# Experts' down products two chunks behind the up products and across experts, in a decode step with top-2-of-8 experts

### What is the reference?

```python
def _swiglu(x, wg, wu, wd):
    return (jax.nn.silu(x @ wg) * (x @ wu)) @ wd

def _moe(x, router, router_b, wg, wu, wd):
    xt = x.reshape(B * L, D)
    logits = (xt @ router).astype(F32) + router_b
    top_v, top_i = lax.top_k(logits, TOP_K)
    top_w = jax.nn.softmax(top_v, axis=-1)
    gate = jnp.sum(jax.nn.one_hot(top_i, N_EXPERTS, dtype=F32) * top_w[..., None], axis=1)
    y = jnp.zeros((B * L, D), F32)
    for e in range(N_EXPERTS):
        y = y + gate[:, e:e + 1] * _swiglu(xt, wg[e], wu[e], wd[e])
    return y.astype(x.dtype).reshape(B, L, D)
...
        x = _layer_norm(DN_ALPHA * x + f, p['ln2_g'][l], p['ln2_b'][l])
```

### What was edited?

- The order of the blocks is made anew. Two chunks of up products are done before the loop; a step c (2 to 12) does both up blocks of chunk c (for c = 11 and 12: chunks 0 and 1 of the next expert) and then the down block of chunk c-2. The transpose of chunk c-1 stands just before that down block. The last round has an order of its own, without up blocks for a next expert. Loads, rounding and splitting of weights follow the same order.
- The scattering of an expert is done in steps 3 to 6 of the next, its gathering in steps 8 to 10 of the one before.
- The sum of an expert is no longer copied in F32: ScalarE multiplies it with the gate of each slot (GSLOT, a maximum over the gated, turned placement) and rounds it to YEH, VectorE takes the rest as YEL, and the scatter multiplies both with a 0/1 placement PLT, two F32R matmuls in place of an F32 one.

```diff
+def chunk_steps(u, last):
+    for c in range(2, FC + 2):
+        x = next_chunk(u, c)
+        x = None if last and x[0] else x
+        ups = [x + (part,) for part in range(2)] if x else []
+        yield c, ups[0:1] + [(0, u, 0, 2)] * (c == 3) + ups[1:2] + [(0, u, c - 2, 2)] * (c >= 3)
...
-                    nact.activation(YE, WF[:, 0:1024], ACT.Copy).then_inc(down_kept, 1)
+                    nact.activation(YEH[:, :], WF[:, 0:1024], ACT.Identity, scale=GSLOT[:, u:u + 1]).then_inc(down_kept, 1)
...
-                v.tensor_copy(PGT[:, u, :], bank).then_inc(placeT_ready, 1)
+                v.tensor_reduce(GSLOT[:, u:u + 1], bank, AX_X, MAX)
+                v.tensor_scalar(PLT[:, u, :], bank, 0.0, None, ALU.is_gt).then_inc(placeT_ready, 1)
...
+            def keep_low(n, u):
+                dve.wait_ge(down_kept, n + 1)
+                v.scalar_tensor_tensor(YEL[:, :], WF[:, 0:1024], GSLOT[:, u:u + 1], YEH[:, :].bitcast(F32), MUL, SUB)\
+                    .then_inc(down_low, 1)
...
-                    mm(mW[:, 2 + q, 0:T], YE[:, P * (i + q):P * (i + q) + P], placed).then_inc(scattered, 1)
+                    mm(mW[:, 2 + q, 0:T], YEH[:, P * (i + q):P * (i + q) + P], placed, True, False)
+                    mm(mW[:, 2 + q, 0:T], YEL[:, P * (i + q):P * (i + q) + P], placed, False, True).then_inc(scattered, 1)
...
+            for c in range(2):
+                for part in range(2):
+                    gate_up(0, 0, c, part, 2 * c + part)
+            turn_hidden(0, 0, 0)
...
-                    for c in range(FC):
-                        if 2 <= c < 6:
-                            pe.wait_ge(down_kept, n + 1)
-                            scatter(n, 2 * (c - 2), PGT[:, 1 - u, :])
-                        gate_up(c, 0)
-                        if c:
-                            turn_hidden(c - 1)
-                        gate_up(c, 1)
-                        if c:
-                            down(c - 1)
-                        if c == 7 and more:
+                    for c, items in chunk_steps(u, last):
+                        if 3 <= c < 7:
+                            pe.wait_ge(down_low, n + 1)
+                            scatter(n, 2 * (c - 3), PLT[:, 1 - u, :])
+                        for item in items:
+                            part = item[3]
+                            if part == 2:
+                                if item[2] == c - 2:
+                                    turn_hidden(m, u, c - 1) if c < FC + 1 or more else None
+                                    if c == 10 and more:
+                                        turn_rows(n + 1, 1)
+                                down(m, u, item[2], last)
+                            else:
+                                gate_up(m, u, c, part, pos(item, last))
+                        if c == 2:
+                            turn_hidden(m, u, 1)
+                        if c == 8 and more:
                             pe.wait_ge(scatter_added, n * 4 + 5)
                             turn_placement(n + 1)
                             gather_rows(n + 1, 0)
-                    if more:
-                        gather_rows(n + 1, 1)
-                    turn_hidden(FC - 1)
-                    if more:
-                        turn_rows(n + 1, 0)
-                    down(FC - 1)
-                    if more:
-                        turn_rows(n + 1, 1)
+                        if c == 9 and more:
+                            gather_rows(n + 1, 1)
+                            turn_rows(n + 1, 0)
```

ScalarE and VectorE do their parts of a step in the same new order, for example on VectorE (`ahead` are the blocks four places on, `gate` the two products that make the hidden chunk):

```diff
+                        for j in ahead:
+                            if j - AHEAD < up:
+                                split_weights(dve, v, m, j)
+                        if c == 2:
+                            keep_low(n, 1 - u)
+                        if up >= 0:
+                            gate(m, u, c)
+                        if c == 10 and more:
+                            split_tokens(n + 1, 1 - u, 0)
+                        if up >= 0 or c == FC:
+                            split_turned(m, u, c - 1)
+                        for j in ahead:
+                            if j - AHEAD >= up:
+                                split_weights(dve, v, m, j)
+                        if c == 10 and more:
+                            split_tokens(n + 1, 1 - u, 1)
```

More of the change, by code:

```diff
@@ L119, with next_chunk, expert_order, pos @@
 assert PAIR % XSLOTS == 0
-def expert_order():
-    seq = []
-    for u in range(2):
-        for c in range(FC):
-            seq += [(u, c, 0), (u, c, 1)]
-            if c:
-                seq.append((u, c - 1, 2))
-        seq.append((u, FC - 1, 2))
-    return seq
-ORDER = expert_order()
-POS = {item: j for j, item in enumerate(ORDER)}
-ROW = [3 * (FC * u + c) + part for u, c, part in ORDER]
+def next_chunk(u, c):
+    return (0, u, c) if c < FC else (u, 1 - u, c - FC)
+def chunk_steps(u, last):
[4 more added lines that the diff above has]
+        yield c, ups[0:1] + [(0, u, 0, 2)] * (c == 3) + ups[1:2] + [(0, u, c - 2, 2)] * (c >= 3)
+def expert_order(last):
+    seq = [(0, 0, c, part) for c in range(2) for part in range(2)]
+    for u in range(2):
+        for c, items in chunk_steps(u, last):
+            seq += items
+    return seq
+ORDER, LAST_ORDER = expert_order(False), expert_order(True)
+FIRST = 4
+assert len(ORDER) == PAIR + FIRST and len(LAST_ORDER) == PAIR
+ORDER += [(d + 1, u, c, part) for d, u, c, part in ORDER[FIRST:FIRST + XSLOTS]]
+def pos(item, last=False):
+    return (LAST_ORDER if last else ORDER).index(item)
+def row_of(item):
+    d, u, c, part = item
+    return 3 * (FC * u + c) + part
 HI_SLOT = [0, 1, 2, 3] * 7 + [0, 1, 2] * 2 + [0, 1, 2, 3] * 8
-assert len(ORDER) == len(HI_SLOT) == PAIR
+assert len(HI_SLOT) == PAIR
 def hi_user_before(j):
@@ L177 @@
 NCON = _const_cols()
+SCRATCH = -(-CC["bo"] // 8) * 8
 def constants():
@@ L336, in program @@
         last_centred = sem("last_centred")
+        down_low = sem("down_low")
         down_kept, scattered, scatter_added = sem("down_kept"), sem("scattered"), sem("scatter_added")
@@ L372, in program @@
         HEH, HEL = sb("HEH", [P, 2, 256], F32R, at=where["V8"]), sb("HEL", [P, 2, 256], F32R)
+        YEH = sb("YEH", [P, D], F32R, at=where["con"] + 4 * SCRATCH)
+        PLT = sb("PLT", [P, 2, T], F32R)
+        YEL = sb("YEL", [P, D], F32R, at=where["half"])
+        assert end[0] <= where["X"]
         ring_low = sb("ring_low", [P, MSLOTS, SLOT], F32R, at=where["ring"])
@@ L521, in program @@
         CNT = ar(8)
-        ar = Area(con, CC["bo"])
+        GSLOT = ar(2)
+        ar = Area(con, SCRATCH)
         YE = ar(D)
-        PGT = ar(2, T)
+        ar.at += 2 * T
         PG = ar(3, P)
@@ L631, in _, with load_expert @@
                     sp.dma_start(con[:, :], A["const"]).then_inc(const_in, 16)
-            def load_expert(m, row, j):
+            def load_expert(m, row, j, item):
                 if m is not None:
                     sp.wait_ge(*used(m, j - XSLOTS))
-                if j in (XSLOTS, PAIR):
+                if j == XSLOTS or j > XSLOTS and item[0] != ORDER[j - 1][0]:
                     sp.sem_inc(rows_begun, 1)
-                sp.dma_start(expert_slot(j), A["moe"][bass.ds(row + ROW[j % PAIR], 1), :, :].rearrange("a p n -> (a p) n"))\
+                sp.dma_start(expert_slot(j), A["moe"][bass.ds(row + row_of(item), 1), :, :].rearrange("a p n -> (a p) n"))\
                     .then_inc(slot_in[expert_in[j % XSLOTS]], 16)
@@ L649, in _ @@
                     sp.wait_ge(*in_ring[j])
-                load_expert(None, 0, j)
+                load_expert(None, 0, j, ORDER[j])
             tail = last_pair(sp)
@@ L654, in _ @@
                 for j in range(XSLOTS, PAIR + XSLOTS):
-                    load_expert(m, rows[j // PAIR], j)
+                    load_expert(m, rows[ORDER[j][0]], j, ORDER[j])
             with sp.Fori(tail, tail + 1) as m:
                 for j in range(XSLOTS, PAIR):
-                    load_expert(m, (NE // 2 - 1) * PAIR, j)
+                    load_expert(m, (NE // 2 - 1) * PAIR, j, LAST_ORDER[j])
             for p in range(4):
@@ L787, in moe_scalar, with keep_turned, bend @@
                 round_tokens(0, 0, part)
-            act.sem_inc(down_kept, 1)
+            nact.activation(YEH[:, :], X[:, 0:4, :].rearrange("p a b -> p (a b)")[:, 0:D], ACT.Copy).then_inc(down_kept, 1)
+            def keep_turned(m, u, c, last=False):
+                b = (FC * u + c) % 2
+                act.wait_ge(hidden_turned, (2 * m + u) * FC + (c + 3))
+                if c >= 2:
+                    act.wait_ge(*used(m, pos((0, u, c - 2, 2), last)))
+                elif c == 1:
+                    act.wait_ge(*used(m, pos((0, 0, FC - 1, 2)) if u else pos((0, 1, FC - 1, 2)) - PAIR))
+                nact.activation(HEH[:, b, :], mA[:, 2 + b, 0:256], ACT.Copy).then_inc(turned_hi, 1)
+            def bend(m, u, c, up):
+                b = (FC * u + c) % 2
+                act.wait_ge(*used(m, up))
```

(141 more changed lines are left out.)

### Where does the old version spend its time?

How to read it: one execution, slowest core, us unless ns; L and a number is a source line. 1 busy time by engine, 2 the same in 40 slices (tenths; PEclk the granted TensorE clock), 3 DMA queues, 4 the chain that set the end, 5 groups by cost and what they waited for, 6 DMA issues and landing times.

```text
span 1869.7 us, 26377 instructions
## 1 busy us (share of the span) xinstructions
PE 1770.5 (95%) x10104; PEld 1499.3 (80%) x10104; DVE 1405.5 (75%) x1695; ACT 938.0 (50%) x975; POOL 15.2 (1%) x32
## 2 busy tenths in 40 slices
PE   7998999989998999899989989999999989999897
PEld 7967889789997978688868767787777768787685
DVE  4958955566655857976668879797898969888795
ACT  4624323243333632532326666665676666666674
POOL 1000000000001000000000000000000000000000
PEclk9989999989999979999979999999999999999999
DMA  6522312355452522331628978898798979989780
GB/s 261 203 75 107 130 46 104 136 201 182 181 184 79 214 83 100 108 113 60 251 86 297 344 263 347 303 339 311 291 341 313 337 265 341 339 327 344 274 315 23
DMA packets 59595, 402.81 MB, mean 215 GB/s; under 512 B 8704, under 2 KB 9376, under 8 KB 11600
## 3 DMA queue, kind: packets, MB, share of 16 engines
q1 hardware_dynamic: 54432, 393.73, 56.5%
q0 software_dynamic: 1600, 3.97, 0.6%
q10 hardware_dynamic: 3440, 3.41, 0.5%
HBM read 396.60 MB, written 4.49 MB: 215 GB/s over the span
## 4 chain that ended last, share of the span: by engine, by line
PE 80%; DVE 10%; ACT 4%; issue 3%; DMA 1%; SPq 0%; DVEq 0%; ACTq 0%
PE mA L2141 49%; PE mW L2141 29%; ACT WH L761 2%; DMA slots<-in_w_in_dram 1%; DVE slots_rounded L1492 1%; PE mA L2065 1%; DVE SQ L1422 1%; DVE SCR L1337 1%; PE mW L2144 0%; DVE V L1923 0%; DVE SCR L1651 0%; DVE BIG L1720 0%; DVE HEL L1267 0%; DVE SQ L1899 0%; ACT L884 0%
## 5 line engine op out<-in xcount | busy, mean ns | idle before, releaser
L1140 DVE TENSOR_TENSOR ring_low<-ring,WH 128x2048 fp32r<-128x2048 f32 x216 | 493.0, 2289 | 91.6 <-ACT WH L761 90.9
L761 ACT ACTIVATE WH<-ring 128x2048 fp32r<-128x2048 f32 x212 | 405.1, 1913 | 74.6 <-PE mW L2141 61.3
L2141 PE MATMUL mA<-XH,slots_rounded 128*128 128x264 f32 x1696 | 363.2, 290 | 2.6 <-DVE SCR L1404 2.6
L2141 PE MATMUL mA<-WH,XEH 128*128 128x512 f32 x704 | 296.2, 421 | 8.8 <-DVE XEL L1216 7.3
L2141 PEld LDWEIGHTS mA<-XH,slots_rounded 128*128 128x128 f32 x1696 | 279.1, 190 | 8.6 <-issue 4.7
L2141 PE MATMUL mA<-WH,XEL 128*128 128x512 f32 x704 | 279.2, 397 | 0.0
L2141 PE MATMUL mA<-ring_low,XEH 128*128 128x512 f32 x608 | 242.0, 398 | 0.0
L2141 PE MATMUL mA<-XL,slots_rounded 128*128 128x264 f32 x672 | 192.9, 287 | 0.0
L2141 PEld LDWEIGHTS mA<-WH,XEH 128*128 128x128 f32 x704 | 134.4, 191 | 40.3 <-DVE ring_low L1140 11.4
L2141 PEld LDWEIGHTS mA<-WH,XEL 128*128 128x128 f32 x704 | 134.0, 190 | 32.3
L932 ACT ACTIVATE BIG<-mA,half 128x264 f32<-128x264 f32 x64 | 30.8, 481 | 208.2 <-PE mA L2141 208.2
(11 more groups left out here) (442 smaller groups left out, 3124.5 us busy)
## 6 DMA issues: line engine op xcount, KB each, us to landing
ring<-in_moe_dram SPq DMA_DIRECT2D x216, 1024.0 KB, 4.8
slots<-in_w_in_dram SPq DMA_DIRECT2D x58, 1024.0 KB, 4.8
more_ring<-in_moe_dram SPq DMA_DIRECT2D x48, 1024.0 KB, 4.8
slots<-in_ffn_up_dram SPq DMA_DIRECT2D x22, 1024.0 KB, 4.9
slots<-in_ffn_down_dram SPq DMA_DIRECT2D x12, 1024.0 KB, 4.8
slots<-in_w_branch_dram SPq DMA_DIRECT2D x8, 1024.0 KB, 5.2
slots<-in_w_out_dram SPq DMA_DIRECT2D x8, 1024.0 KB, 4.8
con<-in_const_dram SPq DMA_DIRECT2D x1, 1441.5 KB, 14.3
```

The costliest lines, as they stand in the source:

```text
L761: nact.activation(WH[:, HI_SLOT[j % PAIR], :], expert_slot(j), ACT.Copy).then_inc(weights_hi, 1)
L1140: v.tensor_tensor(expert_low(j), expert_slot(j), WH[:, HI_SLOT[j % PAIR], :].bitcast(F32), ALU.subtract)\
L2141: return nc.tensor.matmul(out, w, x, start=start, stop=stop, skip_group_check=True)
```

### How long did it take before?

| | |
|---|---|
| median of 3 runs | 1872.62 us (1871.77 to 1878.16) |
| profiled execution | 1871.49 us, span 1869.7 us |
| TensorE matmul busy | 1770.5 us (95%) |
| TensorE weight load busy | 1499.3 us (80%) |
| VectorE busy | 1405.5 us (75%) |
| ScalarE busy | 938.0 us (50%) |
| mean granted TensorE clock | 0.963 |
| HBM | 396.60 MB read, 215 GB/s over the span |

### Did it help?

New time over old: 1.0188, so slower.

The changed kernel takes 1909.03 us (1907.79 to 1910.37) against 1873.54 us before in the same runs: slower by 1.9% (ratio 1.0188, 95% interval 1.0175 to 1.0202). Its profiled execution has a span of 1905.7 us. The forecast was 1832 us.

The account below looks back on a forecast made before the run. TensorE was taken as the bound of the expert stage (busy 207.7 of 216 us). Terms of -19, -4, -19, -7, +1 and +5 us were summed to -43 us; the forecast was 1832 us, range 1814 to 1857.

Parts of the forecast that it names:

- The waits for HEL go, -19 us: At the end of an expert, the last down product's waits for HEL, summing to 19.1 us, were to disappear: -19 us.
- Of the waits for XEL a part stays, -4 us: At the next expert's second half, XEL waits summing to 7.3 us were to go only in part: -4 us.
- VectorE's low part of the sum takes 1.2 us, exposed only in the last expert, +1 us: VectorE's added difference over 1024 columns, about 1.2 us nine times, was to be exposed only in the last one: +1 us.
- With the waits the low clock behind them goes, -19 us: Slow matmuls after boundary waits were to go: seven or eight boundaries at some 2.5 us, -19 us.
- The rounded scatter costs TensorE nothing, -7 us: In the scatter, four rounded matmuls at 0.5 us were to replace F32 records at 0.70 us; 36 pairs give -7 us.
- Drains at more switches, +5 us: Drains at more switches were to add 5 us.
- The way to a slower time that was named, VectorE late at every chunk for its load: VectorE, 93 us of work per 102 us expert, 0.7 us late for each of 88 chunks: +62 us, about 1890 us.

### Why was the prediction wrong?

The main cause: at the boundaries between experts VectorE's queue has a short operation, for which TensorE waits at once, behind a weight split (the subtraction that makes a block's low part) that can't run before TensorE itself has freed a place for the rounded weights. The short operations make XEL, the low part of the next expert's tokens, and YEL, the low part of an expert's rounded sum. TensorE's waits for these two tiles were 65.0 us after the change; before it there were 26.4 us of waits at the same boundaries, for XEL and for HEL, the low part of the transposed hidden chunk. With the making of YEL and of the second half of XEL moved ahead of the weight splits and nothing else changed, the kernel took 1834.45 us instead of 1909.03, and the waits were 19.6 us.

- **The waits for HEL go, -19 us: right.** None is left in the trace after; two up products between transpose and down product are lead enough.
- **Of the waits for XEL a part stays, -4 us: the step that failed first.** They rose from 7.3 to 36.6 us. The forecast gave TensorE more products of lead, and didn't ask what stood ahead of the token split in VectorE's queue. At one kind of boundary the weight split ahead cost 2.3 us, at the other 2.35 and 5.00 us, since there the rounded weights go round in three places instead of four. Splitting the second half of the tokens first alone gave 1871.55 us (XEL waits 9.8 us), moving the three-place stretch away from the boundary alone gave 1876.42 us (XEL waits 16.3 us).
- **VectorE's low part of the sum takes 1.2 us, exposed only in the last expert, +1 us: the second step that failed.** The operation takes 1.28 us, about as priced, but TensorE waited for it nine times, 28.4 us. Made ahead of the weight split, and nothing else changed: 1876.35 us. With the sum in F32 again and no such tile: 1881.11 us.
- **With the waits the low clock behind them goes, -19 us: the link held, with the other sign.** The waits grew, the granted clock of the expert stage fell from 0.98 to 0.95, and the distances of 0.43 us between 512-column matmuls (0.23 at the upper level) rose from 83 to 109. With both operations moved six were left. At 0.2 us each the 83 come to 16.6 us, near the 19, but not spread over seven or eight boundaries at 2.5 us: at four of them 12 to 19 such distances followed the HEL and XEL waits (11 or 12 of them after the XEL wait, where the forecast read eight), and at three others only four. Each us of boundary wait taken away gave 1.4 to 1.8 us of time (26.8 us gave 37.5; 18.6 gave 32.7; 45.4 gave 74.6).
- **The rounded scatter costs TensorE nothing, -7 us: right.** Four rounded matmuls take 0.49 us from start to next start (1241.17 to 1241.66) against 0.70 for the F32 ones: 36 pairs make 7.6 us.
- **Drains at more switches, +5 us: open.** No run isolates this term.
- **The way to a slower time that was named, VectorE late at every chunk for its load, was not what happened.** In the slower kernel VectorE was busy 176.2 of 216 us; in the fastest variant 195.2 of 216. TensorE waited for its XEL and YEL 21 times, because of its order and not its load. The ring four places deep was taken as slack. For whatever stands behind a rounding or a split it is the reverse, as that can't begin before TensorE has come within four blocks of it, and within three in the short stretch.

The terms of the forecast sum to -43 us, which from 1872.62 us gives 1830 and not 1832; the difference is slight. The 1832 us is near the kernel with both operations moved (1834.45 us), but that is partly luck. The forecast priced a schedule that the diff did not contain, and even there 9.8 us of XEL and 9.8 us of YEL waits were left, where the forecast had some 3 and 1. The order of VectorE's operations stands in the diff. For each short operation it can be asked which block stands ahead of it, and which block of TensorE frees that one's place.

The Trainium skill's page "TensorE: Matmul & The Clock Gate", in its section "Architectural detail: the array is 16× 32×32, not 1× 128×128", says of VectorE's and ScalarE's queues that they are strict FIFO, whereas TensorE may pull weight loads forward. For VectorE the trace agrees: in the changed kernel it idled 1.06 us before the weight split at 1225.62, while YEL, whose inputs were ready from 1220.4, stood behind it.

What stays open: with the F32 sum the changed order costs about 9 us against the kernel before; that this is its XEL waits alone wasn't tried separately. In the fastest variant (both operations moved and the three-place stretch elsewhere, 1823.83 us) 7.0 us of YEL waits are left: 2.6 us in the last expert, and five of about 0.84 us where one more weight split still stands ahead of YEL. Moving YEL ahead of that one too was not tried.

### What carries over to other kernels?

When work is moved to run further ahead, write down for every in-order queue what stands before each operation that the critical engine needs next, and which event frees that predecessor. A bulk operation throttled by a ring, whose place the critical engine frees, must not stand ahead of a short one that the same engine needs within the ring's depth; put the short one first: it costs the bulk stream only its own 0.7 to 1.3 us. And price a stall of TensorE above its length, as the lower clock can follow it: here the factor was 1.4 to 1.8.

### What did the runs show of the hardware?

- A wait of TensorE was often followed by a stretch at the lower of its two clock levels (1.2 in place of 2.4 GHz), where matmuls of 512 columns start 0.43 us apart instead of 0.23. In the changed kernel all eight waits of 3.7 and 5.0 us were followed by 8 to 11 such distances, but of the eleven waits of 2.3 to 3.0 us between the experts only six. The length of a wait alone doesn't tell: with both operations moved only one of four waits of 2.35 us was followed by the lower level, and in the kernel before all four waits of 1.79 us were, which came 8 to 10 us after one of 2.35 or 2.36 us.
- In the fastest variant, with 7.4 us of XEL and YEL waits left, the clock granted over two experts is 1.00 (0.95 in the slow kernel).
- Matmuls of a 264-column F32R operand started every 0.12 us; an F32 one leaves two records and takes 0.35 us, so two rounded products are cheaper than one F32 product (0.49 against 0.70 us a pair).
- With TensorE busy 212.2 of 216 us at full clock the loads ran at 338 GB/s, the DMA engines 91% busy, and no engine's wait in the expert loop is put down to a load.
